# Dilated attention scores as two rounded products against doubled keys, with bias rows loaded per pair of heads

**Profile.** How to read it: one execution, slowest core, us unless ns; L and a number is a source line. 1 busy time by engine, 2 the same in 40 slices (tenths; PEclk the granted TensorE clock), 3 DMA queues, 4 the chain that set the end, 5 groups by cost and what they waited for, 6 DMA issues and landing times. The chain is left out here.

```text
span 1397.2 us, 19329 instructions; the slowest of 8 cores (1386.1 to 1397.2 us)
## 1 busy us (share of the span) xinstructions
PE 1255.5 (90%) x7269; PEld 1081.8 (77%) x7269; DVE 835.9 (60%) x1704; ACT 601.5 (43%) x1344; POOL 238.6 (17%) x149
## 2 busy tenths in 40 slices
PE   3999999999999999999497986999999999898697
PEld 1778888888888888887385676888888787878587
DVE  5532264324552264324557778797979888788855
ACT  3344333433344433434223444463737363636353
POOL 1411212111211212110324243101010101010110
PEclk9999999999999999999697998999999999999699
DMA  7602111022112111011312032131312121212021
GB/s 205 104 31 55 45 54 46 30 62 61 42 35 53 50 52 46 31 47 46 121 57 86 16 96 65 35 72 34 78 30 83 38 74 35 73 35 72 12 72 61
DMA packets 75140, 81.79 MB, mean 59 GB/s; under 512 B 30848, under 2 KB 59656, under 8 KB 74792
## 3 DMA queue, kind: packets, MB, share of 16 engines
q1 hardware_dynamic: 75048, 80.55, 21.7%
HBM read 70.31 MB, written 10.22 MB: 58 GB/s over the span
## 5 line engine op out<-in xcount | busy, mean ns | idle before, releaser
L592 PE MATMUL bank<-h_hi,w_hi 128*128 128x512 f32 x672 | 275.3, 410 | 5.5 <-POOL w_lo L2199 5.5
L592 PE MATMUL bank<-h_hi,w_lo 128*128 128x512 f32 x672 | 264.8, 394 | 0.0
L592 PE MATMUL bank<-h_lo,w_hi 128*128 128x512 f32 x672 | 263.7, 392 | 0.0
L2199 POOL TENSOR_TENSOR w_lo<-w_raw,w_hi 128x1024 fp32r<-128x1024 f32 (+1 forms) x58 | 135.5, 2338 | 601.4 <-ACT w_hi L1816 601.4
L1254 DVE SCALAR_TENSOR_TENSOR arena<-bank,arena 128x384 f32<-128x384 f32 (+2 forms) x96 | 51.6, 538 | 249.2 <-PE bank L689 248.9
L592 PEld LDWEIGHTS bank<-h_hi,w_hi 128*128 128x128 f32 x672 | 127.5, 190 | 29.2 <-issue 6.2
L592 PEld LDWEIGHTS bank<-h_hi,w_lo 128*128 128x128 f32 x672 | 127.0, 189 | 28.2
L592 PEld LDWEIGHTS bank<-h_lo,w_hi 128*128 128x128 f32 x672 | 127.7, 190 | 22.7
L1853 ACT ACTIVATE arena<-bank 128x512 f32<-128x512 f32 (+1 forms) x96 | 50.4, 525 | 149.3 <-PE bank L701 148.9
L1844 ACT ACTIVATE arena<-arena 128x192 f32<-128x192 f32 (+2 forms) x192 | 85.0, 444 | 52.9 <-DVE arena L1259 50.0
L1816 ACT ACTIVATE w_hi<-w_raw 128x1024 fp32r<-128x1024 f32 (+1 forms) x82 | 83.5, 1021 | 54.8 <-PE bank L592 43.7
(11 more groups left out here) (252 smaller groups left out, 2434.7 us busy)
## 6 DMA issues: line engine op xcount, KB each, us to landing
w_raw<-d_wA SPq DMA_DIRECT2D x40, 512.0 KB, 3.8
w_raw<-d_wB SPq DMA_DIRECT2D x40, 512.0 KB, 3.9
arena<-d_xT SPq DMA_DIRECT2D x16, 512.0 KB, 8.9
arena<-gate_rows SPq DMA_DIRECT2D x24, 256.0 KB, 5.7
arena<-xch SPq DMA_DIRECT2D x8, 528.0 KB, 4.0
xch<-arena SPq DMA_DIRECT2D x4, 528.0 KB, 6.0
xch<-arena SPq DMA_DIRECT2D x8, 264.0 KB, 4.1
arena<-bias_copies SPq DMA_DIRECT2D x16, 128.0 KB, 8.1
```

Source lines behind the costliest of these rows:

```text
L592: mm = pe.matmul(ps_proj[n][:, :], wt, ht, start=(r == 0), stop=(r == per - 1))
L2199: pool.tensor_tensor(w_lo[:, b, 0:n], w_raw[:, b, 0:n], w_hi[:, b, 0:n].bitcast(F32), ALU.subtract).then_inc(w_lo_done, 1)
```

**Old kernel.**

| | before |
|---|---|
| median of 3 runs | 1401.41 us (1396.31 to 1549.62) |
| profiled execution | 1399.32 us, slowest core's span 1397.2 us |
| granted TensorE clock, cores | 0.957 to 0.965 |
| TensorE products (PE) | 1255.5 us busy, 90% |
| VectorE (DVE) | 835.9 us, 60% |
| ScalarE (ACT) | 601.5 us, 43% |
| GpSimd (POOL) | 238.6 us, 17% |
| DMA queue 1 | 80.55 MB, 21.7% of 16 engines |

**Reference program.**

```python
def banded_attention(q, k, v, bias, half):        # q, k, v: (residues, L, heads, 64)
    kb, vb = key_blocks(k), key_blocks(v)         # each block of 64 queries sees 3 blocks of keys
    s = jnp.einsum('bnqhd,bnkhd->bhnqk', qp, kb, preferred_element_type=jnp.float32)
    s = s * (hd ** -0.5) + bias[None, None]
    s = jnp.where(mask[None], s, NEG_INF)
    m = jnp.max(s, axis=-1, keepdims=True)
    p = jnp.exp(s - m)
    l = jnp.sum(p, axis=-1)
    o = jnp.einsum('bhnqk,bnkhd->bnqhd', p, vb.astype(jnp.float32))
    ...
def dilated_attention_mixer(h, w_in, w_out, rel_bias):
    proj = h @ w_in                               # (1024 tokens, 1024) @ (1024, 5120)
    for g, (win, dil) in enumerate(((128, 1), (512, 4), (2048, 16))):
        ...                                       # tokens split into dil residues, 8 heads of 64
    o = ...                                       # groups mixed by softmax of their log sums
    return (o * silu(z)) @ w_out
# the trunk: norm, this mixer, residual; norm, gated DeltaNet mixer, residual; norm
```

**Modification.** Each head gets a query tile with the rounded queries in its own 64 rows and the remainder in the other 64, and two key tiles (high, low), each held twice, once in each half of the rows. One score tile is then two rounded products for each head, high keys and low keys, accumulated. VectorE makes the query remainders and the key remainders, ScalarE the high keys, and DMAs copy keys from one half of the rows to the other. The span of keys of a tile is widened to 256 columns where they exist. The bias rows are loaded for each pair of heads and unit instead of once, `v_nat` and `zs` move to space that other tensors use later, the first scores of the next pair stand after 48 projection products instead of between two runs of 24, and the waits and zero fills of the old query tiles go.

```diff
+def doublings(u):
+    return 160 * (u // NG) + (64, 96, 160)[u % NG]
+def score_span(g, t):
+    _, k0, lo, hi = q_tile(g, t)
+    return lo if k0 < 0 else 0, 4 * BAND if k0 + 4 * BAND <= S else hi
...
             def scores(g, slot, t, G):
-                q0, k0, lo, hi = q_tile(g, t)
+                q0, k0, _, _ = q_tile(g, t)
+                lo, hi = score_span(g, t)
+                u = G // QT
+                if t == 0:
+                    pe.wait_ge(keys_doubled, doublings(u))
                 pe.wait_ge(biased, G + 1)
                 for e in range(2):
-                    mm = pe.matmul(ps_s[t % 2][:, e * 256 + lo:e * 256 + hi],
-                                   q_sb[:, (G // QT) % 2, e, q0:q0 + P], k_sb[:, (G // QT) % 2, k0 + lo:k0 + hi],
-                                   start=True, stop=True)
+                    for part in range(2):
+                        mm = pe.matmul(ps_s[t % 2][:, e * 256 + lo:e * 256 + hi],
+                                       q_st[:, u % 2, e, q0:q0 + P],
+                                       k_st[:, u % 2, e, part, k0 + lo:k0 + hi],
+                                       start=(part == 0), stop=(part == 1))
                 mm.then_inc(scores_done, 1)
...
-                    project(W + 9, 1, 144, 24)
+                    project(W + 9, 1, 144, 48)
                     first_scores(0, Pn + 1, W + 12)
-                    project(W + 9, 1, 168, 24)
...
# VectorE
-                        out, src = in_group_order(q_sb[r, buf, e, :], ps_proj[n][r, :], g, n)
-                        mv = dve.tensor_copy(out, src)
+                        out, src = in_group_order(q_st[r, u % 2, e, :], ps_proj[n][r, :], g, n)
+                        dve.tensor_copy(out, src).then_inc(q_split, 1)
+                    for e in range(2):
+                        r = own_rows(e)
+                        hi, src = in_group_order(q_st[r, u % 2, e, :], ps_proj[n][r, :], g, n)
+                        out, _ = in_group_order(q_st[other_rows(e), u % 2, e, :], ps_proj[n][r, :], g, n)
+                        dve.wait_ge(q_split, 4 * u + 2 * n + e + 1)
+                        mv = dve.tensor_tensor(out, src, hi.bitcast(F32), ALU.subtract)
                     mv.then_inc(proj_evicted[n], 1)
+                elif kind == "k":
+                    for e in range(2):
+                        r = own_rows(e)
+                        hi, src = in_group_order(k_st[r, u % 2, e, 0, :], banks[n][r, :], g, n)
+                        out, _ = in_group_order(k_st[r, u % 2, e, 1, :], banks[n][r, :], g, n)
+                        dve.wait_ge(k_hi_done, 4 * u + 2 * n + e + 1)
+                        dve.tensor_tensor(out, src, hi.bitcast(F32), ALU.subtract).then_inc(k_lo_done, 1)
+                    dve.wait_ge(k_lo_done, 4 * u + 2 * n + 2)
+                    dve.sem_inc(proj_evicted[n], 1)
...
# ScalarE
+                if kind == "k":
+                    for e in range(2):
+                        r = own_rows(e)
+                        out, src = in_group_order(k_st[r, u % 2, e, 0, :], banks[n][r, :], g, n)
+                        act.activation(out, src, ACT.Copy).then_inc(k_hi_done, 1)
+                    return
...
# sync engine's queue
+            def double_keys(u):
+                dil = GROUPS[SLOTS[u % NG]][1]
+                for n in range(2):
+                    if dil == GROUPS[2][1] and n == 0:
+                        continue
+                    sp.wait_ge(k_lo_done, 4 * u + 2 * n + 2)
+                    for e in range(2):
+                        to, of = (k_st[r, u % 2, e, :, :] for r in (other_rows(e), own_rows(e)))
+                        if dil != GROUPS[2][1]:
+                            per = HALF // dil
+                            to, of = (v.rearrange("p k (r l) -> p k r l", r=dil)[:, :, :, per * n:per * n + per]
+                                      for v in (to, of))
+                        sp.dma_start(to.bitcast(F32), of.bitcast(F32)).then_inc(keys_doubled, 16)
...
+                    load_w(W + 7, W + 7, 1)
+                    double_keys(u + 1)
+                    load_w(W + 8, W + 8, 0)
+                    if p:
+                        load_bias(2, p)
                     exchange(p, 0)
+                    load_w(W + 9, W + 9, 1)
+                    load_bias(0, p + 1)
+                    load_w(W + 10, W + 10, 0)
+                    double_keys(u + 2)
```

More of the change, by code:

```diff
@@ L179, in bank_fills, with own_rows, other_rows @@
     return B0 + 3 * DH + (w - B0 - B_TILES) // 2
+def own_rows(e):
+    return slice(HD * e, HD * e + HD)
+def other_rows(e):
+    return own_rows(1 - e)
+def doublings(u):
[3 more added lines that the diff above has]
+    return lo if k0 < 0 else 0, 4 * BAND if k0 + 4 * BAND <= S else hi
 def in_group_order(buf, bank, g, n):
@@ L214, in program @@
         h_lo = sb("h_lo", [P, KD, S], F32R)
+        with nc.sbuf_tensor("values_by_token", [P, (QT + 1) * P], F32) as values_by_token:
+            v_nat = values_by_token[:, :].rearrange("p (j c) -> p j c", c=P)
         own_hi = sb("own_hi", [P, KD, OWN_WIN], F32R)
+        with nc.sbuf_tensor("gates_in", [P, S], F32) as gates_in:
+            zs = gates_in[:, :]
         own_lo = sb("own_lo", [P, KD, OWN_WIN], F32R)
@@ L229, in program @@
         normw = sb("normw", [P, 3, KD])
+        with nc.sbuf_tensor("heads_in", [P, 12 * S], F32R) as heads_in:
+            q_st = heads_in[:, 0:4 * S].rearrange("p (b e t) -> p b e t", b=2, e=2)
+            k_st = heads_in[:, 4 * S:12 * S].rearrange("p (b e k t) -> p b e k t", b=2, e=2, k=2)
         arena = sb("arena", [P, ARENA])
@@ L241, in take @@
             return v
[L244 to L248, removed]
+        x0 = 9 * S
+        used[0] = 12 * S
         v_pad = take(S + 2 * BAND)
         v_ch = v_pad[:, BAND:BAND + S]
-        v_nat = take(QT + 1, P)
         s_sb = take(2, 2, 4 * BAND)
@@ L255, in program @@
         o_sb = take(4, QT, OC)
-        zs = take(S)
         wgt = take(5, 3, QT, 2)
         o_all = take(PAIRS, S)
+        bias01 = [take(2, 4 * BAND), take(2, 4 * BAND)]
+        bias2 = take(2, P)
         assert used[0] <= ARENA
-        early = o_all.rearrange("p h t -> p (h t)")
+        early = o_all.rearrange("p h t -> p (h t)")[:, S + 2 * P:]
         oneh = early[0:NUM_BUCKETS, 0:NG * REL].rearrange("p (g r) -> p g r", g=NG)
@@ L266, in program @@
         relb = early[0:NUM_BUCKETS, (2 * NG + 1) * REL:(2 * NG + 1) * REL + NG * HEADS]
-        used[0] = k0
+        used[0] = x0
         x_sb = take(KD, S)
-        X_EARLY = (o0 - k0) // S
+        X_EARLY = (o0 - x0) // S
         sq = take(2, S)
@@ L421, in program @@
         exped = sem("exped")
+        q_split = sem("q_split")
+        k_hi_done = sem("k_hi_done")
+        k_lo_done = sem("k_lo_done")
+        keys_doubled = sem("keys_doubled")
         pt_done = sem("pt_done")
@@ L685, in scores @@
             def scores(g, slot, t, G):
-                q0, k0, lo, hi = q_tile(g, t)
+                q0, k0, _, _ = q_tile(g, t)
[3 more added lines that the diff above has]
+                    pe.wait_ge(keys_doubled, doublings(u))
                 pe.wait_ge(biased, G + 1)
                 for e in range(2):
-                    mm = pe.matmul(ps_s[t % 2][:, e * 256 + lo:e * 256 + hi],
-                                   q_sb[:, (G // QT) % 2, e, q0:q0 + P], k_sb[:, (G // QT) % 2, k0 + lo:k0 + hi],
-                                   start=True, stop=True)
+                    for part in range(2):
[3 more added lines that the diff above has]
+                                       start=(part == 0), stop=(part == 1))
                 mm.then_inc(scores_done, 1)
             def turn_probs(g, t, G):
-                pe.wait_ge(q_zeroed, 2)
+                pe.wait_ge(q_zeroed, 1)
                 pe.wait_ge(exped, G + 1)
@@ L1136, in _ @@
             pe.wait_ge(v_padded, 1)
+            project(0, 0, 120, 24)
             first_scores(0, 0, 2)
-            project(0, 0, 120, 24)
             for p in range(PAIRS - 1):
@@ L1218, in scale, with take_out @@
                         split_even(m, k - 1)
-            def take_out(kind, n, g, buf, w):
+            def take_out(kind, n, g, u, w, banks=ps_proj):
                 if kind == "q":
@@ L1224, in take_out @@
                     for e in range(2):
-                        r = slice(HD * e, HD * e + HD)
-                        out, src = in_group_order(q_sb[r, buf, e, :], ps_proj[n][r, :], g, n)
-                        mv = dve.tensor_copy(out, src)
-                    mv.then_inc(proj_evicted[n], 1)
+                        r = own_rows(e)
[7 more added lines that the diff above has]
+                        mv = dve.tensor_tensor(out, src, hi.bitcast(F32), ALU.subtract)
+                    mv.then_inc(proj_evicted[n], 1)
+                elif kind == "k":
[7 more added lines that the diff above has]
+                    dve.sem_inc(proj_evicted[n], 1)
                 elif kind == "z":
@@ L1248, in soften @@
```

(75 more changed lines are left out.)

**Effect.** The edit cost 2.2% of the run time.

The kernel with the change takes 1429.47 us in the median (1427.75 to 1430.97) against 1399.07 us: a ratio of 1.0223, 95% interval 1.0202 to 1.0245. The prediction was 1404 us, between 1386 and 1423. A later repeat gave 1.0226 (1.0151 to 1.0300).

The account below looks back on a forecast made before the run. TensorE was taken to bound layer one; 22 us saved less prices of 7, 7 and 3 left 5 us of gain, against up to 18 us more if narrow tiles run slow. Between both: 1404 us, 8 in 10 between 1386 and 1423.

Parts of the forecast that it names:

- 22 us saved: Layer one's score tiles on TensorE: cheaper rounded products save 5.5 us a pair of heads, 22 us in all.
- 17 us given back: Layer one's prices set against the saving: pair ends 7 us, key copies of dilation 16 7 us, start 3 us.
- Score products at half the cost: Score tiles on TensorE: a rounded matmul tile of 256 columns takes about 0.43 us, half of the fp32 tile.
- The fear that narrow rounded products run slower: Five edge tiles a pair: if narrower than 256 columns runs at fp32 rate or slower, up to 4.5 us more each pair, 18 us.
- Copies of the keys of dilation 16: Keys copied across only after their last half, remainders then 1 MB of DMA: 1.5 to 2 us a pair, 7 us.
- Pair ends: Where a pair ends, split key eviction and VectorE's remainders delay the combination by 2 to 2.5 us, 7 us over three pairs.
- The start at 3 us: At the start, four query evictions instead of two hold the projection banks and the first doubling is exposed: 3 us.

**Why the prediction was wrong.**

**The main cause.** The change made the kernel slower because the waits that it adds in layer one are longer than what its cheaper products save. Where the clock is the same, the last tile of layer one begins 15.3 us later (687.6 against 672.3 us). Taken apart by leaving parts out: the products and the new order alone bring 7.7 us (664.6), the remainders on VectorE cost 10.5 us (675.1), the copies of the keys to the other half of the rows cost 12.5 us (687.6). Where in layer one this comes and goes, against the kernel before (us; means of eight cores without a stretch at 0.81, worked out from the timelines):

```
                                                 the      without     without copies
                                                 change   the copies  and remainders
start, up to the second tile                      +7.0      +7.2        -0.8
last two steps of dilation 4, in four pairs      +14.2      +0.4        +0.4
last step and end of the pair, three times        +4.7      +4.7        +3.1
all other steps                                  -10.5      -9.5       -10.4
last tile of layer one begins                    +15.3      +2.8        -7.7
```

The prediction had 22 us saved against 17 us given back. The steps show 10.5 us saved against some 26 given back: both sides were wrong, the saving by half, and of the prices those of the copies and of the start.

Whole spans go the same way: cores with a clock of 0.95 or more take 1392.3 us before, 1384.4 with neither copies nor remainders, 1397.3 without the copies, and 1413.4 with all. Of these 21.1 us, 15.3 are those of layer one. The other 5.8 lie behind its last tile, where the cores of one kernel differ by more than that (by 10 us before, by 15 after), and their cause stays open.

On top of it, in seven of the eight runs of the changed kernel that were compared, four at first and four in the repeat, some cores have a stretch at a lower clock, and one of those is the slowest core. In the repeat, the slowest core of undisturbed clock takes 1418.1 us in the mean of the runs, against 1397.8 before, so some 20 us would be lost without any such stretch; the median of the runs is 1430.6.

**Score products at half the cost: nearly right.** The prediction said 0.43 us for a rounded tile of 256 columns. It is 0.47, against 0.87 us for the fp32 tile of that width; at 192 columns it is 0.42 against 0.65. The fear that narrow rounded products run slower has no support: four products of 192 columns took less than four of 256. With all tiles at their measured prices the sum of the prediction gives 17 us (estimate: 19 tiles at 0.47, four at 0.42 and one at 0.40 a pair, against 15.3 us before), so 5 of its 22 us went here.

**22 us saved by them: wrong, by the largest amount of all terms.** The prediction multiplied the price of a tile by the number of tiles, as if TensorE ran without a gap and every step were bound by its stream. The steps other than those with a new wait gave 10.5 us. Some give what the tile gives: those of dilation 4 fell from 6.08 to 5.93 us, as 192 columns became 256; most of those of dilation 16 stayed at 5.26 and 5.27, since 128 columns became 256. But in dilation 1, where a tile saves 0.39 us, two of the steps are set by VectorE, which inverts the gates for 3.35 us at a time. Timeline of the kernel after, core 5, in such a step:

```profile
197.47 3.35 DVE L1286 RECIPROCAL gates_in<-gates_in 128x512 f32<-128x512 f32 x1
...
201.47 0.68 DVE L1302 SCALAR_TENSOR_TENSOR arena<-bank,arena 128x512 f32<-128x512 f32 x1
...
202.18 0.69 DVE L1307 TENSOR_REDUCE arena<-arena 128x2 f32<-128x512 f32 x1
...
204.09 0.63 PE L736 MATMUL bank<-ident,arena 128*128 128x128 f32 x4 [1.38 <-issue]
```

The softmax of the tile waits behind the inversion, and TensorE waits for its exponentials. It did so in the kernel before already, 0.64 us in the same place, so the gap could be seen there:

```profile
196.71 0.63 PE L701 MATMUL bank<-ident,arena 128*128 128x128 f32 x4 [0.64 <-issue]
```

The step was 7.09 us and is 7.50, so it gives back what a step before it saved (6.47 to 6.06), and the step between them stays at 6.29 and 6.28 us.

**Copies of the keys of dilation 16 at 1.5 to 2 us a pair, 7 us: the wait right, its price half of what it was.** TensorE waited 8.2 us in four times, 2.0 to 2.1 each. But the two steps around the wait grew by 14.2 us over the four pairs, and leaving the copies out gained 12.5 us in all. For in 21 of 32 places (eight cores, four pairs) the step behind the wait is longer too, 7.55 us instead of 5.92 on one core, and the granted clock there falls to 0.5 (1.2 GHz, the lower level), for 3.4 us in all but one of them (kernel after, core 5, in the second pair; us; busy time and instruction count of each engine; granted clock; DMA share; GB/s):

```profile
288.10:291.50 3.40, 3.40 (x11) 2.72 (x10) 0.29 (x1) 0.84 (x5) 0.00 (x0) 0.50 0.11 16
```

So a wait of 2 us costs 3.8 us here: this unit of dilation 4 takes 51.4 us, and 47.6 without the copies. The Trainium skill, page "TensorE: Matmul & The Clock Gate", Part 1, says that the array's clock is gated by how busy it has been; this case's trace agrees, with the 0.5 behind most of these waits.

**Pair ends at 2 to 2.5 us, 7 us: the mechanism right, the size smaller.** The prediction saw the combination of the groups pushed back by the keys' eviction ahead of it. TensorE's wait for it came to 4.8 us in three pair ends, 1.6 each, where there was none before. With no remainders on VectorE 1.05 us of each is left (3.2 in all); there ScalarE's two pieces of the keys take 2.17 us in front of the combination, where one piece took 1.07 (timeline of that kernel, core 5):

```profile
218.76 2.17 ACT L1867 ACTIVATE heads_in<-bank 64x512 fp32r<-64x512 f32 x2 [4.02 <-PE bank L623]
...
221.92 0.22 ACT L1943 ACTIVATE arena<-arena 128x48 f32<-128x48 f32 x1
...
230.72 1.23 DVE L1360 TENSOR_TENSOR arena<-arena 128x1024 f32<-128x1024 f32 x1
...
232.00 1.09 PE L812 MATMUL bank<-ident,arena 128*128 128x128 f32 x8 [1.05 <-DVE arena L1360]
```

That these pieces cause the rest is read from the timeline and not shown by a run of its own.

**The start at 3 us: wrong, 7 us.** The second tile of the first pair began 7.0 us later in the mean of eight cores (91.7 against 84.7). VectorE does twelve pieces of about 1.06 us where it did four, TensorE waits 7.8 us behind them, and behind that wait the clock is 0.5 for some 6 us (one core). Letting the value projection start on the query evictions alone moved the tile by 1.8 us; taking the remainders out, with the copies out already, moved it by 8.0 (91.9 to 83.9), to 0.8 us before that of the kernel before. The prediction counted the doubled query evictions and left out that the keys' remainders stand on the same engine behind them, before the first scores can begin.

**The clock: not in the prediction at all.** In six of eight cores of the profiled run, and in two of the repeat, the granted clock is 0.81 from 76 to 238 us but for 3.4 us at 0.5, which is neither of its levels of 1.2 and 2.4 GHz. These cores end layer one 17 us later than the others (704.6 against 687.6). What starts the stretch stays open. An idle of 7.3 us put into the kernel before, at the same place, brought no such stretch in layer one in any of eight cores, and neither did the 7.7 us that TensorE waits there in the kernel without copies; in both, two cores show 0.81 later, in layer two, from 815 and 827 us on. The kernel before has cores below 0.95 too, in 11 of 16 runs on one chip and in 1 of 10 on another. On that other chip they were 2 of 80 cores before, 10 of 32 with the change and 14 of 80 with neither copies nor remainders, so the change may make it more frequent, but this was not shown with the numbers at hand. The kernels with parts left out also multiply zeros in place of numbers, and whether that bears on the stretch was not tested. The Trainium skill, page "TensorE: Matmul & The Clock Gate", Part 1, tells of a peak-current limit that takes a whole die to 13/16 of the clock while dense matmuls last. The value of 0.81 agrees; the rest does not: here two cores of a die had it while the other two ran at full clock, and it ended near 238 us within unbroken matmuls.

**What to carry to other kernels.**

A cheaper product on the bounding engine is worth its saving only in the steps which that engine's stream sets: look for the steps whose length has another owner, and count the gain step by step. Operands that must be split and moved across partitions add a chain (round, subtract, copy) between a projection and its first use; compare its length with the distance to that use, for the first unit too, where nothing hides it. On eight cores, compare cores of equal granted clock before a difference is put down to the program, since the slowest core decides the time.

**What the runs showed of the hardware that was not expected.**

- A third value of the granted clock, 0.81, for 149 us at a stretch in layer one, on pairs of cores and not on whole dies: in all 36 compared runs that have cores below 0.95, these are whole pairs of 0 and 1, 2 and 3, 4 and 5, 6 and 7. In layer one it costs a core 17 us (704.6 against 687.6); cores below 0.95 take 10.5 us more than the others over the kernel before (1402.9 against 1392.4 us), 14.3 over the kernel after in the repeat.
- Eviction of a 64x512 piece takes VectorE about 1.06 us where the order of the tokens changes (dilations 4 and 16), and 0.68 to 0.70 where it stays (dilation 1), whether it rounds (0.681 to 1.129 us) or subtracts (0.684 to 1.094): the subtraction is no dearer than the copy. The view of the tile of heads in the kernel after, core 5 (ns min/median/max):

```profile
L1261 DVE CAST heads_in<-bank x48: 681/1073/1129, 56.0 to 629.0; 64x512 fp32r<-64x512 f32 x48
L1267 DVE TENSOR_TENSOR heads_in<-bank,heads_in x48: 684/1058/1094, 58.3 to 630.5; 64x512 fp32r<-64x512 f32 x48
```

- Copies from one half of the rows to the other, inside SBUF, take 3.8 us to land for 256 KB and 5.6 us for 512 KB, near the loads of weights (4.2 us for 512 KB); the page's issues of the kernel after:

```profile
w_raw<-d_wA SPq DMA_DIRECT2D x40, 512.0 KB, 4.2
...
heads_in<-heads_in SPq DMA_DIRECT2D x32, 256.0 KB, 3.8
...
heads_in<-heads_in SPq DMA_DIRECT2D x8, 512.0 KB, 5.6
```
